# Decoder layer on eight cores: gMLP projections first, half of the q, k, v projections beside attention

### Which function is being tuned?

```python
S, D, DFF = 4096, 1024, 2816          # one batch entry per core
h = x @ W_in                          # columns: q | k | v (512 each, 8 heads of 64), u | z (512 each, 8 groups)
u, z = gelu(h_u), gelu(h_z)
q, k = partial_rope(q, positions), partial_rope(k, positions)   # first 16 of 64 dims of a head
# attention: dilations (window, d) in (128,1), (512,4), (2048,16); query t sees t, t-d, ..., t-window;
# the three results of a head are merged with their softmax denominators as weights
A = dilated_attention(q, k, v)
B = u * (masked(W_s[g]) @ LN(z) + b[g])     # in chunks of 128 tokens
x = LN1(alpha * x + concat(A, B) @ W_o)
x = LN2(alpha * x + (gelu(causal_dwconv3(x @ W_a)) * (x @ W_b)) @ W_down)
x = LN3(alpha * x + sigmoid(x @ W_g + b_g) * (p @ W_p))
```

### Which lines change?

- x arrives for the first four blocks, with the weights of u and z, as 24 float32 pieces of 128x1024 through SyncE's queue into eight staging buffers, and is cast by ScalarE and VectorE; for the last four blocks it still comes through GpSimd's casting queue. Each block of x has a place of its own in what is later CC and KT (block 7 in a buffer XTX) and stays until it is overwritten by q and k.
- The order of the projections: u and z of blocks 0 to 3, then u, z of block 4, the rest of block 0, u, z of block 5, the rest of block 1, and so on up to block 7 and block 3.
- The rotary parts, v, q and k of blocks 4 to 7 (56 tiles, called LATE, 480 matmuls) are projected between the attention tiles of the first 2048 tokens, through PSUM banks 6 and 7, and evicted by VectorE.
- Attention runs over all head pairs for tokens 0 to 2047 (76 tiles), then over all head pairs for tokens 2048 to 4095 (96 tiles). In the first half its sums use one pair of PSUM banks instead of two in turn. Scores are issued 3 tiles ahead instead of 2.
- The values are loaded per half and head pair. W_o, x and the layer-norm parameters are loaded once 56 of the 64 sums of attention are done, and the first two tiles of the W_o product are issued after the last mask multiply, before the last normalisation.
- Buffers move accordingly; the weight conversion in DRAM is spread otherwise (7 per block from block 4, then 8, 10 and 11 at a time).

```diff
+    def xT(t8, lo, n):
+        if t8 == 7:
+            return XTX[:, lo:lo + n, :]
+        cs = slice(512 * (t8 + 1), 512 * (t8 + 2))
+        return CC[:, lo:lo + n, cs] if lo < 4 else KT[:, lo - 4:lo - 4 + n, cs]
...
+    PIECES = [x_piece(0, k) for k in range(4)] + [(wu_d[c], wu[c][:]) for c in range(4)]
+    PIECES += [(wz_d[:, 2 * k:2 * k + 2, :], wz[:, 2 * k:2 * k + 2, :]) for k in range(4)]
+    PIECES += [x_piece(t8, k) for t8 in (1, 2, 3) for k in range(4)]
...
+    PROJ, BLOCKS = [], [("uz", t8) for t8 in range(4)]
+    for t8 in range(4):
+        BLOCKS += [("uz", t8 + 4), ("qkv", t8)]
...
+    LATE = [(kind, t8, c) for t8 in range(4, NT) for kind, n in (("rope", 2), ("v", 4), ("qk", 8)) for c in range(n)]
...
+    for q in range(NHALF):
+        share += 1.75 if q in WIN else 0.72
+        LQ[q] = min(len(LATE), int(share))
...
+        def late(n):
+            if n >= 2:
+                pe.wait_ge(s_ev2, n - 1)
+            accumulate(LATE[n], 6 + n % 2).then_inc(s_pj2, 1)
...
-        LA = 2
+        LA = 3
         for q in range(LA):
             qk(q)
-        for q in range(4 * NG):
-            if q + LA < 4 * NG:
+        begun = 1
+        for q in range(NG):
+            if q + LA < NG:
                 qk(q + LA)
             pv(q)
+            while q < NHALF and begun < LQ[q]:
+                late(begun)
+                begun += 1
...
+        pe.wait_ge(s_mk, NG)
+        wo(0, 0, 0)
+        wo(0, 1, 2)
         pe.wait_ge(s_norm, 64)
-        wo(0, 0, 4)
-        wo(0, 1, 6)
-        wo(0, 2, 0)
-        wo(0, 3, 2)
+        wo(0, 2, 4)
+        wo(0, 3, 6)
...
     def act_program(act):
+        def cast(p):
+            act.wait_ge(s_stg[p % 8], 16 * (p // 8 + 1))
+            act.copy(out=PIECES[p][1], in_=piece_shape(p, stage[p % 8][:])).then_inc(s_cta, 1)
...
     def dve_program(dve):
+        for p in (1, 3, 5, 7):
+            dve.wait_ge(s_stg[p], 16)
+            dve.tensor_copy(out=PIECES[p][1], in_=piece_shape(p, stage[p][:])).then_inc(s_ctv, 1)
...
+        for q in range(NG + 2):
+            if q < NG:
+                mask(q)
             if q >= 2 and q - 2 in WIN:
                 attn_out(q - 2)
+            while 0 < q <= NHALF and out_of < LQ[q - 1]:
+                late(out_of)
+                out_of += 1
...
     def sp_program(sp):
+        sp.wait_ge(s_cg, 32)
+        for i in range(2):
+            sp.wait_ge(s_vst[i], 16 * 8)
+        load_values(0, 0)
+        load_values(0, 1)
+        for t8 in range(4, NT):
+            if t8 >= 6:
+                sp.wait_ge(s_acc, 8 * (t8 - 5))
+                load_values(0, t8 - 4)
+            store_values(t8)
+            if t8 < NT - 1:
+                load_tables(t8 + 1)
...
+        sp.wait_ge(s_pj2, len(LATE))
+        load_values(1, 0)
+        for hp in range(1, 4):
+            sp.wait_ge(s_acc, 8 * (3 + hp))
+            load_values(1, hp)
...
-        sp.wait_ge(s_norm, 64)
+        sp.wait_ge(s_acc, 56)
         for i in range(4):
             sp.wait_ge(s_tape[i], 16 * (NCHUNK // 4))
         load_wo()
```

More of the change, by code:

```diff
@@ L51, in tok @@
             return slice(2048 * n + r, 2048 * (n + 1), 16)
[L53 to L72, removed]
+        for hp in range(4):
+            for u in range(n16 + 1):
+                for j in range(4):
+                    out.append(dict(hp=hp, d=16, u=u, j=j, n16=n16,
+                                    blk=[(tok(n16 - u, 4 * j + i), tok(n16, 4 * j + i), None, None) for i in range(4)]))
+            for w in range(4 * n16, 4 * n16 + 4):
+                for u in range(2):
+                    blk = []
+                    for b in range(4):
+                        n = 4 * w + b
+                        if n >= u:
+                            blk.append((slice(128 * (n - u), 128 * (n - u + 1)), slice(128 * n, 128 * (n + 1)), n - u,
+                                        slice(128 * b, 128 * (b + 1))))
+                    out.append(dict(hp=hp, d=1, u=u, w=w, n16=n16, blk=blk))
+                for u in range(2 if w else 1):
+                    blk = []
+                    for r in range(4):
+                        blk.append((slice(512 * (w - u) + r, 512 * (w - u + 1), 4), slice(512 * w + r, 512 * (w + 1), 4),
+                                    4 * (w - u) + r, slice(r, 512, 4)))
+                    out.append(dict(hp=hp, d=4, u=u, w=w, n16=n16, blk=blk))
+                out[-1]["last"] = True
@@ L130, in build @@
[L130 to L157, removed]
@@ L158, in build @@
-    PT = [sb("PT%d" % i, [128, 2, 4, 128], BF16, 203 * KB + 2 * KB * i) for i in range(NPT)]
-    rc = [sb("rc%d" % i, [128, 512], F32, 213 * KB + 2 * KB * i) for i in range(2)]
+    mLU = sb("mLU", [128, 2, 128], BF16, c0 + 512)
+    lnst = sb("lnst", [128, 4, 2, 6], F32, c0 + 1024)
+    zmv = sb("zmv", [128, 4, 4], F32, c0 + 1216)
+    consts = sb("consts", [128, 2], F32, c0 + 1280)
+    invf, nhalf = consts[:, 0:1], consts[:, 1:2]
+    mvr = sb("mvr", [128, 3, 4, 4], F32, c0 + 1312)
+    cwb = sb("cwb", [128, 4 * NF], F32, c0 + 1504)
@@ new lines, in build @@
+    cw, cb = cwb[:, 0:3 * NF], cwb[:, 3 * NF:4 * NF]
+    halo = sb("halo", [128, NF, 2], F32, c0 + 1856)
+    KT = sb("KT", [128, 4, S], BF16, 82 * KB)
+    XTX = sb("XTX", [128, 8, 512], BF16, 114 * KB)
+    wqk = [sb("wqk%d" % i, [128, D], BF16, 122 * KB + 2 * KB * i) for i in range(10)]
+    wv = sb("wv_sb", [128, 8, 512], BF16, 142 * KB)
+    perm = sb("perm_sb", [128, 4, 128], BF16, 150 * KB)
+    TC = sb("TC", [128, 512], F32, 151 * KB)
+    TS = sb("TS", [128, 512], F32, 153 * KB)
+    t1 = sb("t1", [128, 512], F32, 155 * KB)
@@ new lines, in build @@
+    t2 = sb("t2", [128, 512], F32, 157 * KB)
+    rqk = [[sb("rqk%d_%d" % (i, j), [128, 512], BF16, 159 * KB + 2 * KB * i + KB * j) for j in range(2)] for i in range(2)]
+    vst = [sb("vst%d" % i, [128, 512], BF16, 163 * KB + KB * i) for i in range(2)]
+    wu = [sb("wu%d" % i, [128, D], BF16, 165 * KB + 2 * KB * i) for i in range(4)]
+    wz = sb("wz_sb", [128, 8, 512], BF16, 173 * KB)
+    wsm = sb("wsm", [128, 8, 128], BF16, 181 * KB)
+    bsb = sb("bsb", [128, 4, 128], F32, 183 * KB)
+    lzg = sb("lzg", [128, 512], F32, 185 * KB)
@@ new lines, in build @@
+    lzb = sb("lzb", [128, 512], F32, 187 * KB)
+    ug = [sb("ug%d" % i, [128, 4, 512], F32, 189 * KB + 8 * KB * i) for i in range(2)]
+    zg = [sb("zg%d" % i, [128, 512], F32, 205 * KB + 2 * KB * i) for i in range(4)]
+    zn = [sb("zn%d" % i, [128, 512], BF16, 213 * KB + KB * i) for i in range(4)]
+    wsf = sb("wsf", [128, 8, 128], F32, 217 * KB)
+    rt = [sb("rt%d" % i, [128, 256], F32, 155 * KB + KB * i) for i in range(8)]
+    pos_i = sb("pos_i", [128, 256], I32, 163 * KB)
+    ki = sb("ki", [128, 256], I32, 164 * KB)
@@ new lines, in build @@
+    stage = [sb("stage%d" % i, [128, D], F32, 52 * KB + 8 * KB * i) for i in range(4)]
+    stage += [sb("stage%d" % i, [128, D], F32, 126 * KB + 4 * KB * (i - 4)) for i in range(4, 8)]
+    VB = [[{d: sb("VBa%d_%d" % (d, i), [128, 49, 64], BF16, 165 * KB + 18816 * i + 6272 * k)
+            for k, d in enumerate((1, 4, 16))} for i in range(2)],
+          [{d: sb("VBb%d_%d" % (d, i), [128, 97, 64], BF16, (114 * KB, 165 * KB)[i] + 12416 * k)
+            for k, d in enumerate((1, 4, 16))} for i in range(2)]]
@@ L164, in build @@
[L164 to L174, removed]
+    gtmp = [sb("gtmp0", [128, D], F32, 110 * KB), sb("gtmp1", [128, D], F32, 219 * KB + 128)]
+    x1s = [sb("x1_0", [128, 4, D], F32, 114 * KB), sb("x1_1", [128, 4, D], F32, 151 * KB)]
+    wog = [sb("wog%d" % i, [128, D], BF16, 130 * KB + 2 * KB * i) for i in range(8)]
@@ L176, in build @@
+    wple = [sb("wple%d" % i, [128, D], BF16, 146 * KB + 2 * KB * i) for i in range(2)]
+    gT = sb("gT", [128, NF, 512], BF16, 167 * KB)
+    pT = sb("pT_sb", [128, 2, 512], BF16, 189 * KB)
+    ring = [sb("ring%d" % i, [128, D], BF16, 191 * KB + 2 * KB * i) for i in range(NR)]
+    abuf = [sb("abuf%d" % i, [128, 520], F32, 211 * KB + 2080 * i) for i in range(2)]
+    cacc = [sb("cacc%d" % i, [128, 512], F32, 215 * KB + 128 + 2 * KB * i) for i in range(2)]
     G = attention_tiles()
@@ new lines, in piece_shape @@
+    def piece_shape(p, ap):
+        return ap if p in (4, 5, 6, 7) else ap.rearrange("p (k t) -> p k t", k=2)
+    PROJ, BLOCKS = [], [("uz", t8) for t8 in range(4)]
+    for t8 in range(4):
+        BLOCKS += [("uz", t8 + 4), ("qkv", t8)]
+    for what, t8 in BLOCKS:
+        if what == "uz":
+            PROJ += [("u", t8, c) for c in range(4)] + [("z", t8, c) for c in range(4)]
+        else:
+            PROJ += [("v", t8, c) for c in range(4)] + [("qk", t8, c) for c in range(8)]
+    PLACE = {key: i for i, key in enumerate(PROJ)}
@@ L233, in p_tile, with evicted @@
+    LATE = [(kind, t8, c) for t8 in range(4, NT) for kind, n in (("rope", 2), ("v", 4), ("qk", 8)) for c in range(n)]
+    LPLACE = {key: i for i, key in enumerate(LATE)}
+    def evicted(eng, key):
+        if key in PLACE:
```

(186 more changed lines are left out.)

319 lines of the change are left out of this document (149 added, 170 removed).

### What did one profiled run look like?

One profiled execution on the slowest core, in us unless ns is written; L12 is line 12 of the kernel. 1 busy time (PEld: TensorE's weight loads), 2 busy tenths in 40 slices (PEclk: granted clock), 3 DMA queues, 4 the chain that ended last, 5 costly groups with the idle time before them and its releaser, 6 DMA issues.

```text
span 2194.3 us, 35677 instructions; the slowest of 8 cores (2146.3 to 2194.3 us)
## 1 busy us (share of the span) xinstructions
PE 1878.6 (86%) x11353; PEld 948.2 (43%) x11504; DVE 1263.0 (58%) x1683; ACT 788.4 (36%) x1443; POOL 235.3 (11%) x386
## 2 busy tenths in 40 slices
PE   3699999758888659989989989989899998998974
PEld 1344444545666334443443444434444444444332
DVE  1634445335455257388478558648738838838736
ACT  1122232647787334243233324314314314314401
POOL 2212122301000010010010010010000001001011
PEclk9899999878897869999999999999999999999987
DMA  9536544885400544536536535454553653552520
GB/s 153 96 63 98 90 80 72 121 134 87 99 2 2 162 140 118 159 101 199 161 106 178 164 114 172 139 161 121 159 181 96 195 180 89 186 178 86 159 67 39
DMA packets 178722, 269.26 MB, mean 123 GB/s; under 512 B 64944, under 2 KB 81584, under 8 KB 176944
## 3 DMA queue, kind: packets, MB, share of 16 engines
q1 hardware_dynamic: 162624, 228.49, 34.9%
q0 software_dynamic: 15920, 38.48, 12.9%
HBM read 284.01 MB, written 43.38 MB: 149 GB/s over the span
## 4 chain that ended last, share of the span: by engine, by line
PE 60%; DVE 15%; issue 11%; ACT 5%; another core or an unknown queue 3%; DMA 3%; SPq 2%; POOL 1%; DVEq 1%; ACTq 0%; POOLq 0%
PE ps L490 13%; PE ps L479 12%; PE ps L299 7%; PE ps L455 5%; PE ps L295 5%; DVE x L843 4%; PE ps L415 4%; PE ps L437 3%; PE ps L374 3%; DVE lnst L832 3%; DVE cacc L916 2%; ACT PT L628 2%; PE ps L406 2%; DMA wog<-tape 2%
## 5 line engine op out<-in xcount | busy, mean ns | idle before, releaser
L479 PE MATMUL ps<-CC,ring 128*128 128x512 bf16 x2751 | 643.8, 387 | 51.8 <-DVE gT L948 45.8
L479 PEld LDWEIGHTS ps<-CC,ring 128*128 128x128 bf16 x2816 | 277.4, 99 | 387.7 <-issue 83.4
L490 PE MATMUL ps<-ring,gT 128*128 128x512 bf16 x1381 | 303.9, 379 | 2.6 <-DVE gT L948 1.2
L691 ACT ACTIVATE cacc<-cacc 128x512 f32<-128x512 f32 x176 | 110.9, 630 | 429.1 <-DVE cacc L919 429.1
L681 ACT COPY abuf<-ps 128x512 f32<-128x512 f32 x176 | 102.8, 584 | 409.3 <-PE ps L479 409.3
L490 PEld LDWEIGHTS ps<-ring,gT 128*128 128x128 bf16 x1408 | 137.6, 98 | 167.6 <-issue 1.9
L803 DVE TENSOR_TENSOR PT<-PT,mLU 128x1024 bf16<-128x1024 bf16 (+1 forms) x172 | 118.6, 689 | 149.3 <-ACT PT L628 149.2
L916 DVE SCALAR_TENSOR_TENSOR cacc<-abuf,cw,cacc 128x512 f32<-128x512 f32 x176 | 131.7, 748 | 124.8 <-ACT cacc L684 124.8
L628 ACT ACTIVATE PT<-ps 128x1024 bf16<-128x1024 f32 (+1 forms) x172 | 167.9, 1012 | 87.0 <-PE ps L374 87.0
L1026 POOL TENSOR_SCALAR mvr<-mvr 128x1 f32<-128x1 f32 x96 | 43.1, 449 | 1308.4 <-DVE mvr L836 1308.4
L860 DVE SCALAR_TENSOR_TENSOR x<-x,ps 128x1024 f32<-128x1024 f32 x32 | 37.8, 1216 | 238.3 <-PE ps L490 238.3
(11 more groups left out here) (91 smaller groups left out, 1915.3 us busy)
## 6 DMA issues: line engine op xcount, KB each, us to landing
ring<-tape SPq DMA_DIRECT2D x528, 256.0 KB, 2.8
wog<-tape SPq DMA_DIRECT2D x112, 256.0 KB, 5.4
tape<-wch POOLq DMA_DIRECT2D x84, 256.0 KB, 14.2
x<-x SPq DMA_DIRECT2D x32, 512.0 KB, 5.6
out<-x SPq DMA_DIRECT2D x32, 512.0 KB, 4.1
XT<-xT POOLq DMA_DIRECT2D x8, 1024.0 KB, 21.1
VB<-vscr SPq DMA_DIRECT2D x16, 512.0 KB, 6.4
vscr<-vst SPq DMA_DIRECT2D x32, 128.0 KB, 5.1
```

What stands on the lines that cost most here:

```text
L479: ins = pe.matmul(ps[:, 2 * half + f % 2, :], lhsT=ring[m % NR][:, 128 * kc:128 * (kc + 1)], rhs=CC[:, kc, 512 * w:512 * (w + 1)], start=( ...
L490: ins = pe.matmul(ps[:, 2 * tt + hf, :], lhsT=gT[:, f, 128 * tt:128 * (tt + 1)], rhs=ring[m % NR][:, 512 * hf:512 * (hf + 1)], start=(f == ...
```

### How fast was the old version?

| | before |
|---|---|
| median of 3 runs | 2203.35 us (2202.55 to 2364.07) |
| profiled execution, its own time | 2195.95 us |
| span of the profiled core (core 0) | 2194.3 us |
| spans of the eight cores | 2146.3 to 2194.3 us |
| granted TensorE clock, core 0 | 0.932 |
| TensorE busy (matmul) | 1878.6 us, 86% |
| VectorE busy | 1263.0 us, 58% |
| ScalarE busy | 788.4 us, 36% |
| chain that ended last, by engine | TensorE 60%, VectorE 15%, issue 11%, ScalarE 5%, DMA 3% |

### Faster or slower?

Slower: a run takes 2.6% more time than it did.

The changed kernel takes 2259.27 us (median of 4 runs, 2257.17 to 2293.86) against 2202.95 us before: 1.0261 times as long, 95% interval 1.0238 to 1.0284. It is slower by 56 us where 104 us less had been forecast. Some executions of any kernel here run slower at a lower granted clock; medians include them, ratios leave them out.

The account below looks back on a forecast made before the run. Up to the feed-forward part TensorE was taken to bound the kernel where fed, the change acting on four holes. Terms of 27, 17, 30, perhaps 10 and 20 us, together 104 off 2203, gave 2099 us, range 2062 to 2142.

Parts of the forecast that it names:

- The start: First 80 us: first matmul near 15 us, TensorE's hole 25 us instead of 52; minus 27 us.
- The order of the projections: Projections ahead of attention: the prediction gave their new order no term in its sum.
- The wait for the values: Before attention: values load behind the last q and k tiles, later behind score tiles, removing waits; minus 17 us.
- The interleaving: First half of attention: late matmuls fill idle time, 15 us, and clock nears 1 instead of 0.87, another 15; minus 30.
- Three tiles ahead: Second half of attention: scores issued three tiles ahead give perhaps 10 us.
- The end of attention: W_o and x are already there, the first layer norms still stand in the way; minus 20 us.
- The feed-forward part: After attention: no term in the prediction, which put TensorE's bound and the change's holes before it.
- The slower case: Attention's first half: single sum banks and evictions stall, value loads collide with conversion; costs 130 us, 2230 us; slower 0.04.

### Why was the prediction wrong?

The main cause is that the new order of the projections made them stall. The prediction had no term for this: it took the holes of the kernel before, priced their filling, and let the rest of the projections stay as they were. But that rest was the densest part of the kernel (336.3 of 360.5 us busy, clock 0.97), so an altered order had little to win in it. The changed kernel took 325.3 us for work that had fitted in 249 us. With three things reordered again (the stores of v ahead of the loads of the rotary tables, the weight conversions after those stores, the spatial products spread) it took 250.1 us: about 75 us, against a measured slowdown of 56 us.

Point by point; "late tiles" are the 56 projection tiles (rotary parts, v, q and k of the last four blocks) that the change put between the attention tiles:

- **The start, forecast 27 us less** (TensorE idle for 25 of the first 80 us instead of 52). The first matmul came 12.6 us earlier, at 18.4 us. The second block of x was then not there, and the matmuls waited 10.4 us for its cast. TensorE idled 34.5 of the first 80 us, 17.5 less than before. Right in direction, half to two thirds in size.
- **The order of the projections, forecast at nothing: the step that failed.** Two kinds of wait. v was evicted right after the rotary steps, its store stood in SyncE's queue behind table loads that wait for those steps, and it landed beside conversions; the matmuls waited 23.8 us. With the stores put ahead of the table loads the kernel took 2229.35 us, with the conversions put after the stores 2233.23 us, each about 35 us less than the changed kernel by the ratios, and by the same hole. And the four spatial products of a block were issued so close together that each waited for VectorE's output of the one two before, 31.7 us at nine places; spreading them took that to 1.7 us but saved only 17 us, because the wait for v grew to 63.4. With these edits and the late tiles in one run, all in one kernel, the stage was closed; smaller sets of them were not run. The two waits come to 55.5 us, and the whole idle time of the stage fell by 54 (68.0 to 14.0). The other 19 us were TensorE's own time for the same matmuls, 255.5 us at a clock of 0.88 and 236.1 at 0.98. This kernel took 2178.49 us, 86 less than the changed one by the ratios; its late tiles gave back 19 us.
- **The wait for the values, forecast 17 us less.** The wait of 22.2 us before the first sums is gone, but attention is not shorter for it. With the late tiles taken out of it, attention took 349.1 us, and in the kernel with all edits 342.6, against 339.5 before. TensorE's idle time in it was 67 us both before and with all edits: in place of the values it waited 43 us for exp instead of 31, and 23 us instead of 8 for nothing that the profile shows. The DMA engines are busy 0.56 of that stretch instead of 0.43. What moved the wait there was not tested.
- **The interleaving, forecast 30 us less** (15 from filled idle time, 15 from a higher clock). It cost 23 to 30. The kernel with the late tiles in one run before attention, and both pairs of banks for the sums, took 2233.29 us, 30 less by the ratios, and 267 us for the stretch that takes 290.3 interleaved. Both halves of the term failed. TensorE idled 58 us interleaved and 42 apart. The clock of 0.90 in the interleaved half is what the late tiles alone (1.00) and the first half of attention alone (0.82) average to, so the matmuls got no faster. Instead, with one pair of sum banks each window waited for the normalisation of the one before (33.8 us in all), and one eviction of v waited 14.8 us for its store behind 8 conversions and held the masks and the matmuls (12.6 us). The loss is shown; how much of it is the single pair of banks and how much the mixing itself is not. The first half was also priced at 125 us; by itself it took 155.4.
- **Three tiles ahead, forecast 10 us less.** Not shown either way: with two ahead the ratio was 1.0253 (1.0169 to 1.0336) against 1.0261.
- **The end of attention, forecast 20 us less.** Right: 36.5 us less on the cores compared (66.9 to 30.4), 27 in the middle of the eight. The wait for W_o (13.0 us) is gone, and that for the first layer norms fell from 29.4 to 11.0. The weights came earlier, and two of the four tiles of W_o's product that are due there were issued before the last normalisation; the two were not tested apart.
- **The feed-forward part, left out of the sum.** 1396.4 us before, 1405.4 after, but the cores of one execution spread by 13 to 16 us in this stage, and in their middle it is 5 us more. Whether these few us belong to the change is open.

The slower case that the prediction named, one pair of banks and small loads beside the conversions, pointed at true waits with the wrong price and in the wrong place. It asked for more than a microsecond a tile, 130 us in all; the first half lost 23 to 30 us, some 0.3 to 0.4 us for each of its 76 tiles. The larger loss lay in the projections, which neither the forecast nor its counter-case looked at. The sum with the measured terms: 12.6 and 36.5 us gained, 76 lost in the projections, 26 in attention, 9 open.

### What carries over to other kernels?

Before reordering a stage, look whether it has holes at all: a stage that is 93% busy at a clock of 0.97 has little to win, and every producer, consumer and buffer distance in it was part of why. When two steps are moved next to each other, go through each in-order queue that serves them (here SyncE's: a load that waits for step one stood ahead of the store that step two needs) and through the bursts of other DMA queues that fall on the same moment. When a trace shows two waits in series, mend both before judging either: the projections fell by 7 us with the spatial products spread, by 37 with the stores moved, and by 73 with both and the conversions moved as well, though 19 us of that came back as other waits in the tiles behind them. And a higher mean clock over a mixed stretch says nothing until it is compared with the mean of its parts run by themselves.

### What did the runs show of the hardware?

The chain of work that ended last, of the changed kernel, around 141 us (start, us, what):

```profile
139.14 0.54 SPq L1227
139.72 0.66 SPq L1228
140.81 0.59 SPq L1229
141.50 12.73 DMA vscr<-vst
154.31 0.59 ACT vst L678
155.15 3.51 PE ps L362 x8
158.88 1.73 PE ps L362 x8
160.82 1.73 PE ps L362 x8
```

- **A hole costs more than its length.** After the hole of 6.4 us before 155.15, eight matmuls of 128x512 took 3.51 us, the next eight 1.73. The granted clock was 0.53 from 155.15 to 158.70 and 1.00 behind: half clock (1.2 GHz) for some 3.5 us, then full (2.4 GHz). That is 1.8 us on top of the hole. The Trainium skill, on the page "TensorE: Matmul & The Clock Gate", section "Wait — 56ns, not 53.3ns?", gives 426.7 ns from start to start while the array is cold and 215.7 ns once warm; the trace agrees within 3%, with 3.51 / 8 = 439 ns and 1.73 / 8 = 216 ns.
- **A store of 128 KB took 12.73 us to land here, and 1.7 us in the median case of the kernel with all edits** (120 to 310 us). Here seven conversions of 256 KB each from GpSimd's queue and the loads of the rotary tables were under way on the same 16 DMA engines. The Trainium skill, on the page "DMA: Bandwidth & Descriptors", section "Queues, rings and completion order", says that each engine takes turns between its queues, a packet at a time; that fits a short store being slowed by a long burst, though no run here shows the packets' order.
- **Issuing can itself take long.** Two loads of values, of 512 and 32 KB, held SyncE's queue for 31.9 us from 679.2 us on in the changed kernel, beside 11 conversions; the same pair took 4.6 us from 604.3 us on. Everything behind them in that queue starts later, whatever it waits for: the next loads were issued at 711.1 us.
